# Moving the gated projection jobs of the first chunk behind the start of attention

**Profiler page.** How to read it: one execution, slowest core, us unless ns; L and a number is a source line. 1 busy time by engine, 2 the same in 40 slices (tenths; PEclk the granted TensorE clock), 3 DMA queues, 4 the chain that set the end, 5 groups by cost and what they waited for, 6 DMA issues and landing times.

```text
span 1100.9 us, 17497 instructions; the slowest of 8 cores (1084.4 to 1100.9 us)
## 1 busy us (share of the span) xinstructions
PE 1024.8 (93%) x5260; PEld 495.0 (45%) x5362; DVE 624.7 (57%) x969; ACT 520.3 (47%) x693; POOL 159.9 (15%) x193
## 2 busy tenths in 40 slices
PE   4988989999999999989888989999999999999995
PEld 2444545454444454754333434444444444444442
DVE  2785355444442345886944646565656565656587
ACT  5534356576766768657982432222222222222143
POOL 1111033011300202743421200000000000000023
PEclk9999999999999999999999999999999999999998
DMA  8968244243412216413388653121212121312034
GB/s 281 313 203 260 65 133 126 77 117 91 125 49 55 67 30 167 119 46 117 101 277 168 166 131 107 48 101 53 97 57 97 57 96 58 93 62 77 1 126 180
DMA packets 74985, 126.41 MB, mean 115 GB/s; under 512 B 24048, under 2 KB 41072, under 8 KB 74352
## 3 DMA queue, kind: packets, MB, share of 16 engines
q1 hardware_dynamic: 57712, 121.05, 35.7%
q10 hardware_dynamic: 17184, 4.25, 2.5%
HBM read 103.65 MB, written 17.37 MB: 110 GB/s over the span
## 4 chain that ended last, share of the span: by engine, by line
PE 76%; DMA 6%; issue 5%; DVE 5%; ACT 3%; SPq 2%; POOL 2%; ACTq 0%; DVEq 0%; POOLq 0%
PE ps_JB L743 19%; PE ps_SA L762 18%; PE ps_SA L584 10%; PE ps_JB L645 9%; PE ps_OB L607 7%; PE ps_JB L640 3%; PE ps_SA L726 3%; DMA sb_BIG<-sb_BIG 2%; ACT sb_BIG L851 2%; PE ps_JB L607 2%; DMA sb_BIG<-w_in 1%; DMA q_scratch<-sb_BIG 1%; DVE sb_BIG L1284 1%; PE ps_SA L640 1%; PE ps_TB L618 1%
## 5 line engine op out<-in xcount | busy, mean ns | idle before, releaser
L851 ACT ACTIVATE sb_BIG<-ps_SA 128x1024 bf16<-128x1024 f32 (+1 forms) x288 | 278.9, 998 | 89.3 <-PE ps_SA L584 66.3
L743 PE MATMUL ps_JB<-sb_BIG 128*128 128x512 bf16 x1002 | 227.2, 381 | 4.9 <-ACT sb_BIG L896 3.8
L762 PE MATMUL ps_SA<-sb_BIG 128*128 128x512 bf16 x1005 | 226.3, 379 | 4.6 <-DVE sb_BIG L1284 1.8
L896 ACT ACTIVATE sb_BIG<-ps_JB 128x512 f32<-128x512 f32 x128 | 76.0, 596 | 296.0 <-PE ps_JB L743 291.8
L1284 DVE TENSOR_TENSOR sb_BIG<-ps_SA,sb_BIG 128x1024 f32<-128x1024 f32 x128 | 156.6, 1224 | 53.6 <-PE ps_SA L762 53.4
L584 PE MATMUL ps_SA<-sb_BIG 80*128 80x512 bf16 (+3 forms) x640 | 175.3, 355 | 11.7 <-ACT sb_BIG L851 9.5
L743 PEld LDWEIGHTS ps_JB<-sb_BIG 128*128 128x128 bf16 x1024 | 100.4, 98 | 126.4 <-issue 7.1
L762 PEld LDWEIGHTS ps_SA<-sb_BIG 128*128 128x128 bf16 x1024 | 96.7, 98 | 128.9 <-issue 23.4
L1234 DVE TENSOR_TENSOR sb_BIG<-sb_BIG 128x512 bf16<-128x512 f32 x128 | 88.3, 691 | 115.8 <-ACT sb_BIG L896 115.7
L645 PE MATMUL ps_JB<-sb_BIG 128*128 128x512 bf16 x526 | 132.1, 382 | 7.1 <-DVE sb_BIG L1148 3.2
L607 PE MATMUL ps_OB<-sb_BIG 128*128 128x512 bf16 (+3 forms) x493 | 129.1, 349 | 6.5 <-DVE sb_BIG L1186 5.0
(11 more groups left out here) (132 smaller groups left out, 965.7 us busy)
## 6 DMA issues: line engine op xcount, KB each, us to landing
sb_BIG<-w_m SPq DMA_DIRECT2D x32, 1024.0 KB, 6.1
sb_BIG<-x_loc SPq DMA_DIRECT2D x48, 512.0 KB, 6.3
sb_BIG<-w_in SPq DMA_DIRECT2D x10, 1024.0 KB, 13.3
y<-sb_BIG SPq DMA_DIRECT2D x15, 512.0 KB, 2.6
sb_BIG<-r_scratch SPq DMA_DIRECT2D x16, 256.0 KB, 4.2
sb_BIG<-k_scratch SPq DMA_DIRECT2D x8, 512.0 KB, 5.6
sb_BIG<-wtap SPq DMA_DIRECT2D x8, 512.0 KB, 4.6
sb_BIG<-w_out SPq DMA_DIRECT2D x8, 512.0 KB, 5.6
```

The costliest lines, as they stand in the source:

```text
L743: ins = pe.matmul(JB[ft % 2][:], lhsT=W1B[fb % 2][:, k, ft * 128:(ft + 1) * 128], rhs=HN[:, k, 512 * tc:512 * (tc + 1)], start=(k == 0), s ...
L762: ins = pe.matmul(SA[ti % 2][:, half * 512:(half + 1) * 512], lhsT=FF[:, ii % 2, ft, 128 * ti:128 * (ti + 1)], rhs=W2B[:, fb % 2, ft, half ...
L851: a_exp.on(act.activation(out=PTb[:, wi % 3, 0:w], in_=SA[wi % 2][:, 0:w], func=AF.Exp, scale=0.125))
L896: a_rl.on(act.activation(out=rl[:, ft % 2, :], in_=JB[ft % 2][:], func=AF.Relu))
```

**Old kernel.**

| | before |
|---|---|
| time, median of 3 runs | 1104.71 us (1100.92 to 1188.86) |
| time of the profiled execution | 1102.57 us |
| its span, slowest core | 1100.9 us (cores 1084.4 to 1100.9) |
| granted TensorE clock, slowest core | 0.986 |
| TensorE busy | 1024.8 us, 93% |
| VectorE busy | 624.7 us, 57% |
| ScalarE busy | 520.3 us, 47% |
| GpSimd busy | 159.9 us, 15% |
| DMA over the span | 126.41 MB, mean 115 GB/s |
| TensorE in the chain that ended last | 76% |

**Computes.**

```python
def reference(x, g_mix_norm, w_in, b_glu, w_dw, b_dw, g_conv_ln, b_conv_ln,
              w_out, g_mlp_norm, w_mlp_in, w_mlp_out, g_final):   # x: (4, 4096, 1024) float32
    B, S, _ = x.shape
    cos, sin = rope_tables(S, x.dtype)
    h = x
    for l in range(DEPTH):                                        # DEPTH = 1
        xn = rms_norm(h, g_mix_norm[l])
        proj = xn @ w_in[l]                                       # 1024 -> 2560
        q, k, v, u = jnp.split(proj, [512, 1024, 1536], axis=-1)
        to_heads = lambda t: t.reshape(B, S, 8, 64).transpose(0, 2, 1, 3)
        q = partial_rope(to_heads(q), cos, sin)
        k = partial_rope(to_heads(k), cos, sin)
        attn = moba_attention(q, k, to_heads(v))  # blocks of 256 keys: own block, and the 3 past blocks
                                                  # whose mean key has the largest product with the query
        attn = attn.transpose(0, 2, 1, 3).reshape(B, S, 512)
        conv = conformer_conv(u, ...)   # a, g = split(u + b_glu); a * sigmoid(g); causal depthwise conv(31);
                                        # layer norm; swish
        h = h + jnp.concatenate([attn, conv], axis=-1) @ w_out[l]
        ff = jnp.square(jax.nn.relu(rms_norm(h, g_mlp_norm[l]) @ w_mlp_in[l]))
        h = h + ff @ w_mlp_out[l]
    return rms_norm(h, g_final)
```

**Change tried.** The eight jobs of g and a of position 1 leave slot 0 and run among the first jobs of the next stage, between the second and third V job of position 2. All four K jobs of position 2 run in slot 0 in their place; before, two of them ran in a slot of their own behind it. The loads of the weight groups g and a (ldw 3 and 4, 4 MB) are issued at the end of slot 0, behind the load of the bias, and their casts (cw 3 and 4) stand in front of the first two job groups of the next stage. The row tiles 10 and 11 are loaded, normalised and transposed earlier in slot 0, tiles 12 to 15 at other places of the next stage. The total of jobs is the same.

```diff
--- before.py
+++ after.py
@@ -311,7 +311,10 @@
                      "Vo": [(po, "V", i) for i in range(4)], "Vn": [(pn, "V", i) for i in range(4)],
                      "Q": [(pn, "Q", i) for i in range(4)], "G": [(pn, k, i) for i in range(4) for k in "ga"]}
             if c == 0:
-                parts = [kinds[k] for k in ("Vo", "Ko", "Vn", "Kn", "Q", "G")]
+
+                parts, late = [kinds[k] for k in ("Vo", "Ko", "Vn", "Kn", "Q")], kinds["G"]
+            elif c == 1:
+                parts = [kinds["Ko"], kinds["Vo"][:2], late, kinds["Vo"][2:], kinds["Kn"], kinds["Q"], kinds["Vn"], kinds["G"]]
             else:
                 parts = [kinds["Ko"], kinds["Vo"][:2], kinds["Kn"], kinds["Q"], kinds["Vo"][2:], kinds["Vn"], kinds["G"]]
             JOBS += [job for part in parts for job in part]
@@ -352,10 +355,24 @@
         def stage_groups(c):
 
             po, pn = 2 * c, 2 * c + 1
-            jobs = [job for job in JOBS if job[0] in (po, pn)] + ([job for job in JOBS if job[1] == "h"] if c == 3 else [])
-            G = [[] if job in ((2, "K", 0), (2, "K", 1)) else [("jp", job_no[job]), ("job", job_no[job])] for job in jobs] + [[]]
+            late = [job for job in JOBS if c == 1 and job[0] == 1 and job[1] in "ga"]
+            ahead = [(2, "K", i) for i in range(4)]
+            jobs = [job for job in JOBS if (job[0] in (po, pn) or job in late) and job not in ahead] + ([job for job in JOBS if job[1] == "h"] if c == 3 else [])
+            G = [[("jp", job_no[job]), ("job", job_no[job])] for job in jobs] + [[]]
             j0 = 8 * c + 4
+            if c == 1:
+
+                for n, j in enumerate(range(j0, j0 + 4)):
+                    G[6 + n].append(("sq", j))
+                    G[8 + n].insert(0, ("sc", j))
+                    if x_next(j) is not None:
+                        G[9 + n].append(("ldx", x_next(j)))
+                    G[10 + n // 2].append(("tr", j))
+                for g in range(2):
+                    G[g] = [("cw", 3 + g, 0), ("cw", 3 + g, 1)] + G[g]
             for n, j in enumerate(range(j0, min(j0 + 8, NT))):
+                if c == 1 and n < 4:
+                    continue
 
                 g, lag = (n, 1) if n < 4 else (len(jobs) - 10 + 2 * (n - 4), 2)
                 G[g].append(("sq", j))
@@ -401,21 +418,17 @@
             job_half(0, 1, "V", 0), ("ldx", 7), ("cs", 1), ("sq", 8), ("ldx", 9), ("tr", 6), ("ldw", 2, 0), ("tab",),
             job_half(1, 1, "V", 0), ("sc", 8), ("hv",), job_half(0, 1, "V", 1), job_half(1, 1, "V", 1), ("ldw", 2, 1), ("sq", 9),
             job_half(0, 1, "V", 2), ("tr", 7), job_half(1, 1, "V", 2), ("sc", 9), job_half(0, 1, "V", 3), job_half(1, 1, "V", 3),
-            ("cw", 2, 0), ("ldw", 3, 0), job_half(0, 1, "K", 0), ("kw", 0), job_half(1, 1, "K", 0), ("ldw", 3, 1), job_half(0, 1, "K", 1),
-            ("ldw", 4, 0), job_half(1, 1, "K", 1), job_half(0, 1, "K", 2), ("ldw", 4, 1), job_half(1, 1, "K", 2), job_half(0, 1, "K", 3),
-            ("ldx", 10), ("cw", 2, 1), ("kw", 1), ("ldx", 11), job_half(1, 1, "K", 3), ("tr", 8), ("cw", 3, 0), job_half(0, 1, "Q", 0),
-            ("kw", 2), ("ka", 0), ("ka", 1), job_half(1, 1, "Q", 0), job_half(0, 1, "Q", 1), job_half(1, 1, "Q", 1),
-            job_half(0, 1, "Q", 2), ("km", 0), ("cw", 3, 1), job_half(1, 1, "Q", 2), ("oh",), ("qr", 0), job_half(0, 1, "Q", 3),
-            job_half(1, 1, "Q", 3), ("cw", 4, 0), ("tr", 9), ("gate", 0), ("mx", 0, 0), ("bw", 0), ("hw", 0), ("hw", 1), ("br", 0),
-            job_half(0, 1, "g", 0), ("mx", 0, 1), ("cw", 4, 1), job_half(1, 1, "g", 0), ("cs", 2), ("mx", 0, 2), job_half(0, 1, "a", 0),
-            ("sq", 10), ("mx", 0, 3), ("ldx", 12), ("sel", 0), job_half(1, 1, "a", 0), ("hw", 2), ("von", 0),
-            job_half(0, 1, "g", 1), ("ldx", 13), job_half(1, 1, "g", 1), job_half(0, 1, "a", 1), ("bt", 0), job_half(1, 1, "a", 1),
-            job_half(0, 1, "g", 2), job_half(1, 1, "g", 2), ("sq", 11), ("sc", 10), ("sc", 11), job_half(0, 1, "a", 2),
-            job_half(1, 1, "a", 2), job_half(0, 1, "g", 3), job_half(1, 1, "g", 3), ("tr", 10), job_half(0, 1, "a", 3), ("tr", 11),
-            job_half(1, 1, "a", 3), ("hw", 3), ("ldx", 14), ("cs", 3), ("ldx", 15), ("ldx", 16),
+            ("cw", 2, 0), ("ldx", 10), job_half(0, 1, "K", 0), ("kw", 0), job_half(1, 1, "K", 0), ("ldx", 11), job_half(0, 1, "K", 1),
+            job_half(1, 1, "K", 1), ("tr", 8), job_half(0, 1, "K", 2), ("cw", 2, 1), ("sq", 10), job_half(1, 1, "K", 2), job_half(0, 1, "K", 3),
+            ("sc", 10), ("kw", 1), job_half(1, 1, "K", 3), ("tr", 9), ("cs", 2), ("sq", 11), job_half(0, 1, "Q", 0), job_half(1, 1, "Q", 0),
+            job_half(0, 1, "Q", 1), ("oh",), job_half(1, 1, "Q", 1), ("sc", 11), ("tr", 10), ("kw", 2), job_half(0, 1, "Q", 2),
+            job_half(1, 1, "Q", 2), ("km", 0), job_half(0, 1, "Q", 3), job_half(1, 1, "Q", 3), ("tr", 11), ("ka", 0), ("ka", 1),
+            job_half(0, 2, "K", 0), ("gate", 0), ("mx", 0, 0), ("bw", 0), ("qr", 0), ("mx", 0, 1), ("mx", 0, 2), ("mx", 0, 3), ("sel", 0), ("von", 0),
+            job_half(1, 2, "K", 0), job_half(0, 2, "K", 1), job_half(1, 2, "K", 1), ("bt", 0), ("br", 0), job_half(0, 2, "K", 2), job_half(1, 2, "K", 2),
+            job_half(0, 2, "K", 3), job_half(1, 2, "K", 3), ("ldw", 3, 0), ("ldw", 3, 1), ("ldx", 12), ("ldw", 4, 0), ("ldw", 4, 1),
+            ("ldx", 13), ("cs", 3), ("ldx", 14), ("ldx", 15), ("ldx", 16),
         ]))
-
-        slots.append((None, [job_half(n, 2, "K", i) for i in range(2) for n in range(2)]))
+        slots.append((None, []))
         A_SLOTS = len(slots)
         for wi in range(NU):
             slots.append((wi, []))
@@ -508,7 +521,7 @@
             for item in items:
                 kind = item[0]
                 if kind == "jp":
-                    b = ("J0", "J1", "S0", "S1", "S2", "S3")[n_job % 6] if si < A_SLOTS - 1 else ("J0", "J1")[n_job % 2]
+                    b = ("J0", "J1", "S0", "S1", "S2", "S3")[n_job % 6] if si < A_SLOTS else ("J0", "J1")[n_job % 2]
                     n_job += 1
                 elif kind == "tr":
                     b = ("T", "O")[item[1] % 2] if si < A_SLOTS else "T"
```

**Predicted.** It took TensorE to bound the kernel nearly everywhere, so only gaps count: 1104.7 - 8 + 10 + 4 + 1.5 = 1112 us, taken as 1110 since some waits overlap; 8 times in 10 between 1097 and 1121 us.

**Effect.** Change in run time: +3.0%.

| | before | after |
|---|---|---|
| time, median | 1102.8 us | 1133.8 us |
| ratio to before, 95% interval | | 1.0299 [1.0253, 1.0345] |
| span of the slowest core in the profiled execution | 1100.9 us | 1130.9 us |
| median span of the eight cores | 1092.3 us | 1123.9 us |
| TensorE busy, slowest core | 1024.8 us, 93% | 1038.6 us, 92% |

The change makes the kernel 3.0% slower. The median before counts one slow run of 1188.9 us; the ratio leaves it out and compares with the median of the others, 1100.9 us. The timeline of TensorE on the slowest core after answers to the earlier trace rows; the columns are the same (start us, us, engine line, operation, count, and in brackets the idle time before and what ended it).

A forecast was written before the change was run, and what follows sets the result against it.

The forecast's parts named there:

- The wait at the seam: Between chunk 0's gating and the first score product: with only 6 us of K work, TensorE idles near 10 us.
- 16 us of way: After chunk 0's gating: selection about 5 us, two K jobs' evictions about 3.7, bias store and load perhaps 7.
- The late weights: Next stage: the last 4 MB land some 15 us after the bias's load; gated jobs wait another 4 us.
- The gaps that would go: Before the first score product: 2.98 us store wait, about 1.8 half clock, some 3 shorter waits; about 8 us gained.
- The half clock: Added with the gated jobs' wait for the last weights: perhaps 1.5 us of low TensorE clock.
- -8 + 10 + 4 + 1.5: Whole kernel: gaps gained, seam idle, late weights and low clock, added to 1104.7 us, give 1112 us.

**Why the prediction was wrong.**

The prediction was 1110 us (1097 to 1121) and no change beyond 2%; the kernel took 1133.8 us, 3.0% more.

The main cause of the outcome: TensorE did the same matmuls from its first job to the gating of chunk 2 (the product from which that chunk's blocks are selected) in 235.2 instead of 201.5 us, because it stood still for 23.0 us more and was busy for 10.7 us longer at a lower granted clock. No single wait makes most of it; the largest, for the bias, is 6.9 us. More than half of the new idle time, 13.0 us, lies between the first score product and the gating of chunk 1, where the moved jobs went. Undoing the change step by step divides the 33.7 us: 3.1 us went when the last weights were loaded early again, 9.3 us more when the gated jobs also went back behind the gating, 12.3 us more when the next stage also got its old order, and 9.0 us stayed with four K jobs and two tiles done early ahead of attention. By the ratios of the whole times the same steps are about 5, 6, 14 and 8 us. Two of them are not pure. The 12.3 us hold some 3.5 us of waits for exponentials that belong to places left empty in that one run, so they are an upper bound for the order itself. The 9.0 us hold a later gating, because the weights loaded early again delay one of the tiles (TensorE idles 4.6 us ahead of the gating of chunk 0, against 2.2 in the change and 1.1 before).

Point by point:

- **The wait at the seam, 10 us: right in size, partly by luck.** The prediction said that, without the gated jobs, selection and bias would be uncovered where the stage ahead of attention meets the first attention units, and TensorE idle for about 10 us. Measured were 3.5 us for the selection, ahead of the transposes of the bias, and 6.9 us for the bias (mean of the cores). The forecast set 16 us of way against 6 us of K jobs; on the slowest core the way took 18.9 us, and TensorE worked for 8 of them, since the last 16 matmuls took 5.10 us at half clock. The two errors nearly cancel. Without the eight gated jobs the kernel before took the same time (ratio 0.9994, 0.9967 to 1.0022), though 13.8 us of matmuls were gone. They had filled time that TensorE would have idled (9.4 us more of it) or worked through at half clock.
- **The late weights: right in size, but not a second, separate cost.** 4 us of waiting at the casts were forecast, 4.8 us came. With the bias made a constant and loaded early the time stayed at 1133.4 us, and on core 0 the wait at the casts grew from 4.2 to 9.0 us. With the waits for bias and casts both taken away 1127.2 us were left. So these two waits, on which the prediction was built, explain about a quarter: 9.1 of 33.7 us. The share is rather too low, since the gating came 2.7 us later in that run and the wait for the selection stayed.
- **The gaps that would go, 8 us: this step failed.** It took for granted that the next stage takes six more jobs and gives their work back at full speed, with no wait of its own. The gaps that it named did go: between the gating of chunk 0 and the first score product TensorE had 3.1 us of waits before, and after the change none but those for selection and bias. But the next stage got new ones. Between the first score product and the gating of chunk 1 the idle time rose from 3.2 to 11.3 us, the wait at the casts left out. In all, idle time other than the three waits of the seam did not fall, it rose by 7.8 us (35.3 less 10.4 less 4.8 is 20.1 us, against 12.3). With the gated jobs back at their place, but the new order of the next stage kept, the kernel still took 1121.9 us, with waits for transposes, key loads and gated evictions; with that order undone as well its ratio was 1.0076.
- **The half clock, 1.5 us: mis-sized.** The longer busy time is 10.7 us. It was put down once, behind one wait, while new gaps opened in many places. Of the 8 us of gaps about 1.8 us were half clock to be gained (5.30 less 3.62 is 1.7 us), a spell that the slowest core had and core 0 did not (the same 16 matmuls in 3.61 us).

The prediction added up -8 + 10 + 4 + 1.5. Measured in the stretch were +7.8 us of other waits, 10.4 us for selection and bias, 4.8 us at the casts and 10.7 us of longer busy time: 33.7 us, nearly all of the 31.6 us by which the median core got slower. What a repair of each would give is another matter: the K jobs at half clock lie ahead of the wait for the bias, so faster ones would have lengthened that wait.

The clock is read from the windows of core 0 after the change (columns: length, busy us of PE, PEld, DVE, ACT, POOL, granted clock, DMA share, GB/s):

```profile
80.00:85.00 5.00, 0.00 (x0) 0.00 (x0) 0.00 (x0) 0.00 (x0) 0.00 (x0) 0.76 0.98 219
85.00:90.00 5.00, 4.28 (x16) 1.98 (x17) 0.88 (x2) 2.95 (x4) 0.00 (x0) 0.50 1.04 388
...
95.00:100.00 5.00, 2.77 (x16) 1.38 (x15) 1.05 (x3) 1.52 (x3) 0.00 (x0) 0.97 0.97 292
100.00:105.00 5.00, 3.01 (x8) 1.11 (x9) 0.71 (x2) 3.82 (x6) 0.00 (x0) 0.50 1.01 380
```

After the empty stretch TensorE works at 0.50, the lower level of 1.2 GHz, and it does so again after the wait near 100 us; before the change the whole stretch had 1.00 on this core. The Trainium skill, page "TensorE: Matmul & The Clock Gate", section "What's actually happening", says that the array's clock passes fully or by half according to how busy TensorE has been of late; the trace agrees, with 0.50 behind both gaps.

What stays open: which part of the next stage's order costs the most, and how the 9.0 us divide between the early K jobs, the early tiles and the weights. One suspect, transposes standing two to a group, cost nothing that can be measured when tried alone in the kernel before (ratio 1.0016, 0.9988 to 1.0044). The later key loads (3.4 against 0.9 us of waits on core 0) and the selection of chunk 1 falling together with GpSimd's products (below) were seen in the trace only, and not tried by themselves; the second lies behind the gating of chunk 1, where idle time rose by only 1.2 us.

**What to carry to other kernels.**

Before moving work off a crowded stage, ask what it covers there: work that fills a wait can be free where it stands and cost its full price elsewhere (here 13.8 us of matmuls could be left out of the kernel before without a change in time, and gave back 13.3 us when left out behind the start of attention), so it must not be counted as time saved. A stage whose engines walk one common list in order is not a bucket that takes more jobs at their busy price; put each reordered wait into the sum, or forecast a range that has room for the whole stage's gaps. Where several waits hang on the same queue one behind another, taking one away can lengthen the next, as with the bias and the casts here; undo the change in steps and compare a stretch with the same work in it.

**What the runs showed of the hardware.**

Some of VectorE's passes took twice as long and more while GpSimd multiplied the attention outputs by their normalising factors (the products below). The timeline of core 0 after the change:

```profile
180.90 6.36 POOL L1353 TENSOR_TENSOR sb_BIG<-sb_BIG 64x512 bf16<-64x512 f32 x4 [0.39 <-POOL sb_st L1329]
...
181.23 1.57 DVE L1014 TENSOR_TENSOR sb_BIG<-sb_BIG 128x512 f32<-128x512 f32 x1
...
186.06 1.48 DVE L1157 TENSOR_SCALAR sb_BIG<-sb_BIG 128x512 f32<-128x512 f32 x1
```

And before the change, the same selection and the same products:

```profile
141.07 0.69 DVE L1001 TENSOR_TENSOR sb_BIG<-sb_BIG 128x512 f32<-128x512 f32 x1
...
151.99 5.62 POOL L1340 TENSOR_TENSOR sb_BIG<-sb_BIG 64x512 bf16<-64x512 f32 x4 [0.39 <-POOL sb_st L1316]
```

The selection's pass L1014 took 1.57 us where its like before the change (L1001) took 0.69 us, ahead of GpSimd's products, and L1157 took 1.48 us against 0.41 to 0.43 us when GpSimd did nothing. A copy out of PSUM in the midst of the products (L960) took its usual 0.68 us. The Trainium skill, page "SBUF — State Buffer", section "SBUF: two separate sides", says that GpSimd and those VectorE passes that run in a two-port mode or have two inputs in SBUF share a pair of ports as an exclusive lock, and that the loser waits for the other's whole instruction; these durations agree: both passes ended 0.3 to 0.6 us after the GpSimd instruction that was running when they began (its ends were at 182.24 and 187.26 us). Before the change GpSimd's products started about 10 us after that selection, so the shift of the stage's list brought the two together.
